# Attention scores in four passes of 64 columns, and a new order of transposes and weight halves on VectorE

**Trace summary.** The page is one execution under the profiler, slowest core; times in us unless marked ns, Lnnn a source line. Parts: engine busy times, 40 slices in busy tenths (PEclk is TensorE's granted clock), DMA queues, the critical chain, the costliest instruction groups (busy, mean ns, idle before and its releaser), DMA issues.

```text
span 2077.1 us, 40416 instructions
## 1 busy us (share of the span) xinstructions
PE 1974.3 (95%) x16314; PEld 1901.3 (92%) x16314; DVE 1249.3 (60%) x1500; ACT 736.6 (35%) x881; POOL 189.6 (9%) x261
## 2 busy tenths in 40 slices
PE   6999999998999988899999989999999999999997
PEld 5988998998988877789998889999999999999996
DVE  6365556445677776656664676666644566666444
ACT  4343434344322222224453443333333333333333
POOL 4010101111000000000920140000000000000000
PEclk7999999999999999999999999999999999999998
DMA  8435636453877777857554645555355555554553
GB/s 269 146 100 162 204 96 199 148 183 120 284 283 283 264 261 283 299 166 252 174 192 133 218 142 167 166 166 162 124 167 167 190 162 162 162 162 157 167 167 101
DMA packets 305939, 384.75 MB, mean 185 GB/s; under 512 B 6194, under 2 KB 279250, under 8 KB 305058
## 3 DMA queue, kind: packets, MB, share of 16 engines
q1 hardware_dynamic: 300466, 365.36, 53.0%
q0 software_dynamic: 4896, 18.13, 2.8%
q10 hardware_dynamic: 496, 0.11, 0.0%
HBM read 370.70 MB, written 12.88 MB: 185 GB/s over the span
## 4 chain that ended last, share of the span: by engine, by line
PE 82%; DVE 7%; DMA 4%; ACT 3%; issue 2%; POOL 2%; ACTq 0%; DVEq 0%; SPq 0%; POOLq 0%
PE bank L2027 19%; PE bank L2028 18%; PE bank L2035 18%; PE bank L2039 6%; PE bank L2561 5%; PE bank L2560 5%; PE bank L2565 4%; DMA raw<-w_in_dram 3%; DVE raw L1497 2%; PE bank L2043 2%; DVE w_lo L1224 2%; ACT w_hi L755 2%; PE bank L2305 1%; PE bank L2306 1%; PE bank L2309 1%
## 5 line engine op out<-in xcount | busy, mean ns | idle before, releaser
L2027 PE MATMUL bank<-xn_hi,w_hi 128*128 128x288 f32 x3120 | 857.9, 302 | 29.3 <-ACT w_hi L755 16.4
L1224 DVE TENSOR_TENSOR w_lo<-raw,w_hi 128x2048 fp32r<-128x2048 f32 (+2 forms) x289 | 608.7, 2107 | 454.2 <-ACT w_hi L755 445.6
L2028 PE MATMUL bank<-xn_lo,w_hi 128*128 128x288 f32 x3120 | 850.7, 299 | 0.0
L755 ACT ACTIVATE w_hi<-raw 128x2048 fp32r<-128x2048 f32 (+2 forms) x289 | 504.4, 1746 | 777.1 <-PE bank L2035 452.3
L2027 PEld LDWEIGHTS bank<-xn_hi,w_hi 128*128 128x128 f32 x3120 | 596.5, 191 | 42.3 <-ACT w_hi L755 20.3
L2028 PEld LDWEIGHTS bank<-xn_lo,w_hi 128*128 128x128 f32 x3120 | 595.9, 191 | 0.1
L2035 PE MATMUL bank<-xn_hi,w_lo 128*128 128x288 f32 x3120 | 447.8, 296 | 2.5 <-DVE w_lo L1224 2.5
L2035 PEld LDWEIGHTS bank<-xn_hi,w_lo 128*128 128x128 f32 x3120 | 425.0, 189 | 3.1 <-DVE w_lo L1224 2.7
L2560 PE MATMUL bank<-f_hi,w_hi 128*128 128x288 f32 x704 | 191.4, 296 | 0.0
L2561 PE MATMUL bank<-f_lo,w_hi 128*128 128x288 f32 x704 | 190.8, 297 | 0.0
L2560 PEld LDWEIGHTS bank<-f_hi,w_hi 128*128 128x128 f32 x704 | 132.5, 188 | 0.1
(11 more groups left out here) (441 smaller groups left out, 1863.5 us busy)
## 6 DMA issues: line engine op xcount, KB each, us to landing
raw<-w_in_dram SPq DMA_DIRECT2D x44, 2048.0 KB, 8.7
raw<-w_ffn_gate_dram SPq DMA_DIRECT2D x22, 2048.0 KB, 8.0
raw<-w_ffn_up_dram SPq DMA_DIRECT2D x22, 2048.0 KB, 8.1
raw<-w_ffn_down_dram SPq DMA_DIRECT2D x32, 1408.0 KB, 6.5
raw<-cache_k_dram SPq DMA_DIRECT2D x64, 512.0 KB, 5.5
raw<-cache_v_dram SPq DMA_DIRECT2D x64, 512.0 KB, 8.0
raw<-w_out_dram SPq DMA_DIRECT2D x8, 2048.0 KB, 9.0
w_pm_raw<-w_proj_m_dram SPq DMA_DIRECT2D x8, 1024.0 KB, 8.8
```

The lines of the kernel that those rows point to most:

```text
L755: nc.scalar.activation(like(wh[ph.half(c)], src), src, ACT.Copy).then_inc(hi_ready, 1)
L1224: nc.vector.tensor_tensor(like(wl[ph.half(c)], src), src, like(wh[ph.half(c)], src).bitcast(F32), ALU.subtract).then_inc(slot_read[ph.slot ...
L2027: mm(out, wh[half][:, k, :], rh[:, k, 0:n], start=k == 0, stop=False)
L2028: mm(out, wh[half][:, k, :], rl[:, k, 0:n], start=False, stop=False)
```

**Old kernel.**

| | before |
|---|---|
| time, median of three runs | 2075.79 us (2074.8 to 2079.19) |
| profiled execution: its time, and its span | 2078.66 us, 2077.1 us |
| TensorE busy | 1974.3 us (95%) |
| VectorE busy | 1249.3 us (60%) |
| ScalarE busy | 736.6 us (35%) |
| chain that ended last | TensorE 82%, VectorE 7%, DMA 4%, ScalarE 3% |
| TensorE busy and granted clock, 566 to 618 us (one of the first four samples) | 49.59 of 52.00 us, 0.97 |
| the same, 768 to 814 us (one of the later four) | 38.32 of 46.00 us, 0.93 |
| the same, 857 to 890 us (the last sample's end) | 24.49 of 33.00 us, 0.95 |

**Reference program.**

```python
q_m, k_m, v_m, o_m, if_pre, q_a, k_a, v_a, g_m, g_a = jnp.split(xn @ W['w_in'], IN_OFFSETS, axis=-1)
...
past_k = cache_k[l][page_table].reshape(DB, past, MOBA_HEADS, MOBA_DH)   # 8 samples, 8 pages of 128 keys
...
gate = jnp.einsum('bthd,bnhd->bthn', qq, kbar)          # blocks of 256 keys; the best 3 past blocks are kept
s = (jnp.einsum('bthd,bthnkd->bthnk', qq, kg) - slopes * dist)
p = jax.nn.softmax(s.reshape(B, qb, H, -1), axis=-1).reshape(s.shape)
return jnp.einsum('bthnk,bthnkd->bthd', p, vg)
...
u = jax.nn.sigmoid(g_m) * (h_m @ W['w_proj_m']) + jax.nn.sigmoid(g_a) * (h_a @ W['w_proj_a'])
x = x + u @ W['w_out']
```

**Modification.** The scores of a sample are made in four passes of 64 columns, one for each transposed half of a buffer, where two passes of 128 columns waited for two halves each. On VectorE the transposes of the next sample come before the end of the sample's turn, with the low parts and gates in another order. The first unit of w_proj_a goes to the buffer of w_proj_m, which is used as a fourth slot. The first K pages wait for their own buffer alone, the repeat of the queries comes earlier on TensorE, the samples' columns of the attention output are split before the last gate tile ends, and the first tiles of w_out are taken by quarters of their input.

```diff
-    p_pa = Phase(plan, 4, [two] * 2, 4, 4, (1, 2))
+    p_pa = Phase(plan, 4, [two] * 2, 4, 4, (3, 1))      # slot 3 is the buffer of w_proj_m
...
 def k_pages(b, first=False):                            # SyncE
     for r in range(4):
-        hold(sp, kv_read[r // 2], b * 2)
+        if first:
+            hold(sp, slot_read[1 + r // 2], ring_free[1 + r // 2])
+        else:
+            hold(sp, kv_read[r // 2], b * 2)
...
-for u in range(2):
-    sp.wait_ge(kv_read[u], 2 * NB)
-    pa_load(0, u)
+pa_load(0, 0)
+sp.wait_ge(kv_read[0], 2 * NB)
+pa_load(0, 1)
+sp.wait_ge(kv_read[1], 2 * NB)
...
 def second_half(b, last):                               # ScalarE
     if last:
         pa_hi(0, 0)
+        act.wait_ge(d_h, NB)
+        a_copy(hah[:, :, TP:NT], hsd[:]).then_inc(d_hi, 1)
...
 # VectorE, before the first sample
+                    elif j == 1:
+                        k_blocks(0, 0)
+                        k_blocks(0, 1)
                     elif j == 3:
                         lo(p_gm, 0, 0, 0, src256(p_gm.slot(0), 0))
-                        k_blocks(0, 0)
-                        k_blocks(0, 1)
+                        k_blocks(0, 2)
+                        k_blocks(0, 3)
...
 def first_half(b, last):                                # VectorE
-    k_blocks(b, 2)
-    k_blocks(b, 3)
     gm_lo(i0, 1)
     gm_sig(i0, 0)
     softmax(b)
...
     pm_lo(i1, 0)
+    k_blocks(b + 1, 0)
+    k_blocks(b + 1, 1)
+    gm_sig(i1, 1)
     pm_lo(i1, 1)
-    gm_sig(i1, 1)
+    um(i1, 0)
     rows_in(b)
-    um(i1, 0)
     if last:
         gg_lo(0, 0)
     else:
         gm_lo(b * 2 + 2, 0)
+    k_blocks(b + 1, 2)
     um(i1, 1)
-    k_blocks(b + 1, 0)
-    k_blocks(b + 1, 1)
+    if last:
+        gg_lo(0, 1)
+    k_blocks(b + 1, 3)
 def second_half(b, last):                               # VectorE
-    k_blocks(b, 2)
-    k_blocks(b, 3)
-    gg_lo(i0, 1)
-    gg_sig(i0, 0)
     softmax(b)
     gg_lo(i1, 0)
-    gg_sig(i0, 1)
+    gg_sig(i0, 0)
     gg_lo(i1, 1)
     row_sums(b)
+    gg_sig(i0, 1)
     gg_sig(i1, 0)
-    rows_in(b)
     if last:
         pa_lo(0, 0)
+        rows_in(b)
+        dve.wait_ge(d_hi, 1)
+        nc.vector.tensor_tensor(hal[:, :, TP:NT], hsd[:], hah[:, :, TP:NT].bitcast(F32), ALU.subtract).then_inc(d_lo, 1)
+        pa_lo(0, 1)
     else:
         gg_lo(b * 2 + (2 - NB), 0)
-    gg_sig(i1, 1)
-    if not last:
+        rows_in(b)
         k_blocks(b + 1, 0)
         k_blocks(b + 1, 1)
+        gg_lo(b * 2 + (2 - NB), 1)
+        k_blocks(b + 1, 2)
+        k_blocks(b + 1, 3)
+    gg_sig(i1, 1)
...
 def scores(b):                                          # TensorE
     pe.wait_ge(d_q, b * 4 + 4)
-    for q in range(2):
-        pe.wait_ge(d_kt, b * 4 + (2 * q + 2))
-        keys = raw[1 + q][:].rearrange("p (n c) -> p n c", n=4)
+    for r in range(4):
+        pe.wait_ge(d_kt, b * 4 + (r + 1))
+        keys = ring(r).rearrange("p (n c) -> p n c", n=2)
         for z in range(2):
             for j in range(4):
                 for m in range(GROUPS):
                     h = 4 * z + m
-                    last = one(B[7][m * NS:(m + 1) * NS, q * P:(q + 1) * P].rearrange("p (n r) -> p n r", n=4), W[:, (4 * h + j) * NS:(4 * h + j + 1) * NS],
+                    last = one(B[7][m * NS:(m + 1) * NS, r * 64:(r + 1) * 64].rearrange("p (n r) -> p n r", n=2),
+                               W[:, (4 * h + j) * NS:(4 * h + j + 1) * NS],
                                keys[:, :, h * DH + 32 * j:h * DH + 32 * j + 32], start=z == 0 and j == 0, stop=z == 1 and j == 3)
-        last.then_inc(kv_read[q], 1)
+        if r % 2:
+            last.then_inc(kv_read[r // 2], 1)
...
-for j in range(4):                                      # TensorE, w_out
-    tile(p_wo, 0, j // 2, j, j, x_sem=None if j else x_ulo)
+for j in range(2):
+    pe.wait_ge(hi_ready, p_wo.conv(0, j + 1))
+    pe.wait_ge(evac_done[p_wo.bank(j)], p_wo.evacs(0, j))
+    for q in range(3):
+        wo_chunks(j, q)
+for j in range(2):
+    wo_chunks(j, 3)
+    tile_lo(p_wo, 0, 0, j, j)
```

More of the change, by code:

```diff
@@ L36 @@
 W_GA = W_GM + D
-SLOTS = 3
+RING, SLOTS = 3, 4
 GROUPS = P // NS
@@ L97, in __init__ @@
         self.units, self.convs, self.tiles, self.iters = units, convs, tiles, iters
-        self.slots = [s % SLOTS for s in slots[:len(units)]]
+        self.slots = [s % RING if s >= SLOTS or len(slots) > SLOTS else s for s in slots[:len(units)]]
         self.loads_per = [16 * sum(d for u, (d, r) in enumerate(units) if self.slots[u] == s) for s in range(SLOTS)]
@@ L183, in build @@
     p_gm = Phase(plan, NB, [two], 4, 4, (0,))
+    plan["loads"][3], plan["reads"][3] = 16 * NB, 2 * NB
     p_gg = Phase(plan, NB, [two], 2, 2, (0,))
-    p_pa = Phase(plan, 4, [two] * 2, 4, 4, (1, 2))
+    p_pa = Phase(plan, 4, [two] * 2, 4, 4, (3, 1))
     p_wo = Phase(plan, 4, [two] * 2, 4, 4)
@@ L215, in sem @@
             return ctx.enter_context(nc.semaphore(name))
-        raw = [put(f"raw{s}", [P, UNIT]) for s in range(SLOTS)]
+        raw = [put(f"raw{s}", [P, UNIT]) for s in range(RING)]
         wh = [put(f"w_hi{s}", [P, KT, P], F32R) for s in range(2)]
@@ L314, in build @@
         pm_w = put("w_pm_raw", [P, H * 256])
+        raw.append(pm_w)
         assert top[0] <= moba_end
@@ L326, in build @@
         U2 = put("x_u", [P, KT, NT])
-        ut = put("x_tmp", [P, NT])
+        ut = at("x_tmp", [P, NT], moba_end)
         top[0] = s0
@@ L385, in build @@
         const_in, ones_set, params_in, outs = sems("", "const_in ones_set params_in small_outputs_stored")
-        landed = [sem(f"raw_landed{s}") for s in range(SLOTS)]
-        slot_read = [sem(f"slot_read{s}") for s in range(SLOTS)]
+        landed = [sem(f"raw_landed{s}") for s in range(RING)]
+        slot_read = [sem(f"slot_read{s}") for s in range(RING)]
         hi_ready, gemm_done = sems("", "hi_ready gemm_done")
@@ L418, in build @@
         pm_landed, pm_read = sems("pm_", "landed read")
+        landed.append(pm_landed)
+        slot_read.append(pm_read)
         (c_kvt, c_kvc, c_out, c_step, c_pv, c_sc, c_st, c_rows, c_sstep, c_spv, c_ctx, c_chi, c_clo, c_xo) = sems("c_",
@@ L517, in page_of, with k_pages @@
                 return sp.value_load(ptab[0:1, ds(b * PAGES + (2 * r + n), 1)], min_val=0, max_val=N_PHYS - 1)
-            def k_pages(b):
+            def k_pages(b, first=False):
                 for r in range(4):
-                    hold(sp, kv_read[r // 2], b * 2)
+                    if first:
+                        hold(sp, slot_read[1 + r // 2], ring_free[1 + r // 2])
+                    else:
+                        hold(sp, kv_read[r // 2], b * 2)
                     for n in range(2):
@@ L535, in _ @@
             gm_load(0)
-            for s in (1, 2):
-                sp.wait_ge(slot_read[s], ring_free[s])
-            k_pages(0)
+            k_pages(0, True)
             sp.wait_ge(a_lo, 4)
@@ L1041, in _ @@
             second_half(NB - 1, True)
-            act.wait_ge(d_h, NB)
-            a_copy(hah[:, :, TP:NT], hsd[:]).then_inc(d_hi, 1)
             for j in range(1, 4):
@@ L1053, in _ @@
                     hi(p_wo, 0, 0, 0, src256(p_wo.slot(0), 0))
-            for j in range(1, 4):
+                    hi(p_wo, 0, 0, 1, src256(p_wo.slot(0), 1))
+            for j in range(2, 4):
                 hi(p_wo, 0, j // 2, j, src256(p_wo.slot(j // 2), j % 2))
@@ L1670, in _ @@
             dc.end(NB // 2)
-            dve.wait_ge(d_hi, 1)
-            nc.vector.tensor_tensor(hal[:, :, TP:NT], hsd[:], hah[:, :, TP:NT].bitcast(F32), ALU.subtract).then_inc(d_lo, 1)
             dve.wait_ge(d_lo, 1)
@@ L1686, in pa_body @@
                 for j in range(4):
-                    if j or not first:
+                    if j > 1 or not first:
                         pa_lo(i, j)
@@ L2249, in mo_attn, with q_repeat @@
                     pe.wait_ge(a_tmp, p + 1)
+            def q_repeat():
+                pe.wait_ge(a_qs, 4)
+                for n in range(4):
+                    for i in range(4):
+                        last = one(B[2 + n // 2][32 * i:32 * i + 32, n % 2 * 256:n % 2 * 256 + 256],
+                                   ident[:, 32 * n:32 * n + 32], qs[:].rearrange("p h s -> p (h s)"))
+                last.then_inc(d_rep, 1)
             def mo_body(i, gemm, attn):
                 for j in range(6):
+                    if not gemm and j == 3:
+                        q_repeat()
                     if attn:
@@ L2258, in mo_body @@
                         tile_hi(p_gm, 0, 0, 0, 0)
[L2259 to L2265, removed]
                     if not gemm and j == 4:
@@ L2413, in mem_rows, with wo_chunks @@
                 last.then_inc(tp_done, 1)
-            for j in range(4):
-                tile(p_wo, 0, j // 2, j, j, x_sem=None if j else x_ulo)
+            wo_out = [G[p_wo.bank(j)][:, 0:NT] for j in range(2)]
+            wo_half = [p_wo.half(j) for j in range(2)]
+            def wo_chunks(j, q):
+                if not j:
```

(8 more changed lines are left out.)

**After the run.** The edit saved 1.3% of the run time.

The changed kernel takes 2049.53 us (median of 4 runs, 2046.33 to 2053.02) against 2075.3 us in the same comparison: 25.8 us faster, ratio 0.9874 with a 95% interval of 0.9852 to 0.9897. The time lies in the predicted range of 2022 to 2058 us; the prediction's sum promised 36 us.

What follows compares the result with a forecast made beforehand. The prediction took TensorE, which should never stop in the decode attention, as the bound. Gains and costs summed as 16 + 14 + 3 + 9 - 5 - 1 = 36 us, giving 2040 us, range 2022 to 2058.

Steps and rivals of the forecast that it cites:

- The early weight load: Later four samples: low half after two transposes sends the next load about 4.5 us earlier; 16 of 18.5 us back.
- The transposes: TensorE's waits behind VectorE's page transposes: scores by single page pairs and earlier transposes win 14 of 25.0 us.
- every microsecond of a stop is won: Decode attention: TensorE runs in order, so each microsecond it stops is on the path that sets the end.
- The end of the attention: Stop before the attention projection, 3.5 us: loading the projection's weight early into the free buffer gives 3 us.
- The clock: After each of four stops, some 25 matmuls run at 1.2 GHz instead of 2.4; 9 us counted back.
- The price of narrow instructions: Score matmuls: 64 columns estimated at 18 ns, 0.7 us more for each sample, some 5 us lost in all.
- Low halves behind late pages: VectorE's low halves that now wait behind late pages: 1 us allowed as a loss.
- The rival in the prediction: Scores: narrow instructions cost 30 ns, 31 us; VectorE held by pages, about 10 us won; 2097 us; slower given 0.04.

**Why the prediction was right, and which of its steps failed.**

The direction and the range were right: 2049.5 us against a forecast of 2040. The cause of the gain is VectorE's new order in the later four samples: the low half of a weight (VectorE's part of its split, which frees the slot for the next load) between the second and the third page transpose, all four transposes before the sample's turn ends, and a gate's reciprocal that stood before them now behind. With this order alone put into the kernel before, the run took 2054.2 us (ratio 0.9889, some 23 us), where the whole change took 2049.5 (0.9874). The stretch from the start of the fifth sample's value products to that of the eighth's fell from 136.9 to 116.5 us by it, and to 114.2 with the whole change.

- **The early weight load** was put at 16 us of the 18.5 us that TensorE stood for a weight's high half (ScalarE's part of the split). Right: 18.5 became 2.9 us. With this low half put back behind the fourth transpose the stretch was 13.4 us longer (127.6 against 114.2), and 12.1 us of the stop were back. What the step left out is that the load does not win this alone: with the low half alone moved, the kernel before won 7.4 us (2066.4 against 2073.8 in its comparison, ratio 0.9969). The low half, 2.25 us, then put off the third and fourth transposes, and the second score pass stood 4.6 us for them, where it had stood 2.4. Only the whole order, with the gate's reciprocal (2.3 us) behind the transposes too, brought the 23 us.
- **The transposes** were to give 14 of 25.0 us, by finer score passes and an earlier start. The wait fell by 17.5 us, but little of that reached the time. 13.4 us of it lay before the fifth sample's values, and there the time stayed as it was (749.2 us before, 749.0 after): with 4.2 us for a high half and 1.4 us unexplained, 19.0 us of stops went, and 18.5 us came, 11.8 unexplained and 6.7 for the low half of w_proj_m. So the step that every microsecond of a stop is won was wrong here. In the later samples 11.6 us became 7.5. The finer passes were worth 2 us of wait: with two passes of 128 columns in the changed kernel it was 9.5 us.
- **The end of the attention** was put at 3 us; the run from the eighth sample's values to its end became 6.3 us shorter. The wait before the projection (3.5 us) and that before the first tile of w_out (3.0 us, now 1.6) lie there. Five kernels with the new end took 1183.3 to 1184.6 us for this stretch, three with the old one 1189.3 to 1192.1; which of its parts counts was not tested.
- **The clock** was put at 9 us: some 25 matmuls at 0.24 us after each of four stops, in place of 0.12. At the higher level the chain of the kernel before shows 0.13 (`791.71 0.13 PE bank L2027`). From the fifth to the eighth sample's values the stretch became 22.8 us shorter; 15.4 of them are stops (22.9 us before, 7.5 after), and the other 7.3 are TensorE's busy time (114.06 us before, 106.72 after) for the same products, with the granted clock at 0.94 before and 1.00 after. With the new order alone, and two passes as before, it was 107.42 us at 0.99. So the clock's part is about 7 us there, and the step was about right.
- **The price of narrow instructions is the step that failed.** The prediction asked only what one of them takes, 18 ns for 64 columns where 128 take 30, and charged 5 us. They take 14.1 ns (the 272 score instructions of a sample in 3.84 us), so four passes take no more than two, where nothing else stops them. But with the four passes TensorE stood 11.8 us, within the scores and once in the tile behind them, with no engine to blame, and with the two passes 0.4 us. Taking the passes back alone brought the kernel to 2037.0 us, ratio 0.982 against 0.9874: the four passes that the change is named for cost about 11 us of what the orders had won. TensorE's stops account for some 8 of them; the rest can be scatter.
- **Low halves behind late pages** were put at 1 us and cost 6.7. VectorE's program now waits for landed key pages in the first four samples ahead of a low half of w_proj_m that TensorE needs (22.0 us of VectorE's time, in eight waits, stand before such pages). To put that low half first did not help: 10.4 us of waits for an output bank took its place, and the kernel took 2053.7 us, ratio 0.991.

So the range held with both sides of the sum mis-sized: gains counted as 42 us came to about 47 (15.6 + 17.5 + 6.3 + 7.3), and costs counted as 6 came to about 17 (10.3 us more of unexplained stops, and 6.7). The difference is near the 29.4 us between the two traces. That the forecast of 2040 came close owes something to this balance. The other parts of the change (the first pages' own wait, the earlier repeat of the queries) were not tested alone.

The rival in the prediction was that narrow instructions cost as much as wide ones, with VectorE held up by pages. Its second half happened, at 6.7 us. Its first half did not: the passes cost about 11 us, but by the stops and not by what the instructions take.

Where TensorE stops without a releaser: the stops lie where a stretch of program is run for the first time, the first sample (its loop's first turn), the fourth (written out) and the fifth (the second loop's first turn), and not in a loop's later turns. The eighth, written out too, had none in the changed kernel, where its scores wait for transposes; with the low half put back behind the fourth transpose it had one of 1.3 us. First sample, and then the second (TensorE's score line, L2052):

```profile
513.07 1.76 PE L2052 MATMUL bank<-raw,d_q_blocks 128*32 128x64 f32 x109 [0.44 <-issue]
516.53 1.99 PE L2052 MATMUL bank<-raw,d_q_blocks 128*32 128x64 f32 x127 [1.71 <-issue]
520.63 0.56 PE L2052 MATMUL bank<-raw,d_q_blocks 128*32 128x64 f32 x18 [2.11 <-issue]
...
570.61 3.78 PE L2052 MATMUL bank<-raw,d_q_blocks 128*32 128x64 f32 x256
```

In the first turn TensorE halts for 1.7 to 2.1 us after 109 and after 127 matmuls, each with its weight load; in the next turn it runs 256 in one go. The DMA queue for instructions moved four packets more, of 16 KB each, in the changed kernel (packets, MB, share, before and after); the changed kernel with two passes moved 59 again, and with as many wide instructions 63:

```profile
q8 instruction: 59, 0.97, 0.2%
```

```profile
q8 instruction: 63, 1.03, 0.2%
```

The packets' times fit the stops. In the changed kernel one landed at 515.0, 519.2, 672.7, 678.8 and 731.3 us, and the five stops over 1 us ended at 516.5, 520.6, 674.1, 680.5 and 732.7, each 1.4 to 1.7 us behind a landing. In the later turns of the first loop, from 557 to 671 us, the queue moved nothing, and there were no unexplained stops. The two packets of the first sample left 4.1 us apart. 128 narrow matmuls with their loads take about 1.8 us, and TensorE then stands about as long again; 128 wide ones, at 30 ns each, take 3.9 us.

The Trainium skill ("Runtime: NRT & Kernel Launch", Instruction fetch mechanics) says that code comes in blocks of 16 KiB, 256 instructions, into a buffer that for TensorE holds 2048. The packets agree in size, and 127 matmuls with their loads are 254 instructions. The same section calls the cost of a block's end mostly hidden; here it nearly is in two passes of 128 columns (0.4 us of stops), and it is not for 64.

With as many instructions at the wide pace the stops were 4.0 us, so in that one run pace makes most of the cost, and new code by itself some of it. That the stops are the fetch of code is read from these times and counts; the profile itself names no releaser.

**What to carry to other kernels.**

Before a pass is cut finer, count its instructions where they run for the first time: here pairs of 14 ns ran ahead of the packets of new code by all that the trace shows, and the narrow passes cost some 11 us, though the instructions themselves took no longer. Where one engine both frees a weight slot and prepares the next operand, look for an order in which both come early, and move what nobody waits for yet (here a gate's reciprocal) behind them: the early low half alone gave 7 us, the whole order 23. A stop that goes is won only if no other stands ready behind it: in the first samples 19.0 us of stops went and 18.5 us came. A wait for data from memory in an engine's program holds up all that stands behind it; moving one victim ahead makes the next one wait.

**What was not expected of the hardware.**

Score matmuls of 64 columns on 32 columns of the array (128*32 in the rows) started every 14.1 ns, those of 128 columns every 30 ns, and other matmuls of 32 columns on the same 128*32 form every 15.5 ns in the kernel before: from 64 to 32 columns the step did not fall. DMA moved 329 to 347 GB/s over whole turns of the later samples in the changed kernel, against 268 to 283 before: the same loads, in turns of 38 us in place of 45 to 46.
